# Rows split before they are squared, the first weight unit in halves, and eight products of ones at the start: a two-layer hybrid attention block on one core

## The chip, the cores and the metric

The kernel runs on one core of one Trainium2 chip. Engines are called PE (TensorE), ACT (ScalarE), DVE (VectorE), POOL (GpSimd) and SP (SyncE, which only issues loads and stores here). They run side by side, each in the order of its own program, and wait for one another by semaphores. The metric is the device time of one execution in microseconds (us), the median of the runs. "k" below counts pieces of 128 of the 1024 model dimensions.

## The reference

x has 512 tokens of 1024 numbers. Two layers run one after the other; each reads x, and adds to it.

```python
xn = rms_norm(x, attn_norm[l])           # x * rsqrt(mean(x*x) + eps) * gain
(nsa_q, kv_c, kv_s, kv_w, nsa_g, cq, ckv, k_rope_raw, gate_a, gate_b) = split_cols(xn @ w_in[l])
o_a = nsa_attention(...)                 # 8 heads: compressed, selected and window branch; keys roped
o_b = mla_attention(...)                 # 8 heads with low-rank q and kv
merged = sigmoid(gate_a) * (o_a @ nsa_w_o[l]) + sigmoid(gate_b) * (o_b @ mla_w_o[l])
x = x + merged @ w_out[l]
hn = rms_norm(x, mlp_norm[l])
x = x + square(relu(hn @ w_up[l])) @ w_down[l]
# after both layers: rms_norm(x, final_norm)
```

## The kernel before

Everything is kept transposed: a tile has 128 model dimensions on the partitions and the 512 tokens along it, so x is eight rows of 128x512. Each float32 operand of a product is split in two parts, hi (the value as float32r) and lo (the rest), and a product is three matmuls, hi·hi, hi·lo and lo·hi (`three`, lines 1375 to 1377). ACT makes the hi part (`split_hi`, line 587 for weights), DVE the lo part (`split_lo`, line 911), for some units POOL (line 487).

Weights come as units of 128x1024 (eight blocks of 128x128). SP loads them into two staging slots, a unit is split into one of two slots of `wsplit`, and PE uses it for 24 matmuls of 512 columns (8 values of k, three each). Units go through the slots in one fixed order: a unit can be split only when PE has used the unit two places before it, and a slot of the staging buffer is loaded again when its unit has been split. In each layer the first units are KC, VC, KS, V0, KW, V1, Q0 (PREFIX); KC, VC, KS and KW are products of 24 matmuls of 512 columns, V0 and V1 of 48 matmuls of 256 columns into the two S banks.

The norm is not applied to x ahead of the products. For each row ACT squares x (line 593) and writes the hi part of x times the gain (line 594); DVE adds the squares into F[2] (line 922) and writes the lo part (line 915): `square` and `norm_sum`. PE forms the mean of the squares (`mean_square`, line 1395, eight matmuls of one column), ACT takes the root (line 598), DVE the reciprocal (line 928) and a diagonal, and PE spreads it over the partitions into bank S0 (`spread`, line 1400, a float32 product that the trace shows as two passes). ACT copies that to rs (line 602), and DVE scales the products' results with it as they leave PSUM.

The order around the change is written out by hand, engine by engine:

- PE: KC (each k waits for its row), mean_square, VC with the spread ahead of k = 5, KS, then V0, which waits for rs and for its own weights, and so on.
- ACT, at the start: four loads of x on its own queue (two rows each), hi of unit 0, then for every row square and hi. At the start of the loop over layers: hi of unit 1 (VC), root; then, unit by unit of PREFIX, first the hi split of the unit two places on, then that unit's other work. Under KC that is hi of KS, the copy of rs, and `swap` of KC's tile for the rope (line 623, four activations); under VC it is hi of V0 and then copies.
- DVE, at the start: lo of unit 0, then for each row sum and lo, the cast of masks (line 941). In the loop: lo of VC, four copies of parameters (lines 1184 to 1187), the diagonal, lo of KS, two tables times rs (lines 1195, 1196), KC's rope.
- POOL: lo of V0 in each layer; at the start the load of all parameters, two memsets, and three loads of constants once x's second pair has landed.
- SP: unit 0, then, after x's third pair, unit 1; after the fourth pair, two units of the narrow kind; then all other units as slots come free.

At the end of a layer the last eight products of w_down add to x row by row, and each row's `square` and `norm_sum` for the next layer follow (n = 2l + 2). After the second layer the same rows feed the final norm: `mean_square`, `root(L * 2)`, a reciprocal (line 1350), a spread in halves (line 1773), and the output.

## Time and profile before

| | |
|---|---|
| median of 3 runs | 1552.65 us (1551.73 to 1553.31) |
| profiled execution, its own time | 1552.64 us |
| its span, first to last instruction | 1550.8 us |
| DVE, ACT, POOL busy, share of the span | 58%, 47%, 28% |
| granted clock of PE, mean | 0.994 |
| PEclk line of the page, 40 slices of the span | 9 (90% or more) in 39, 8 in the last |
| loads and stores, mean over the span | 100 GB/s |

The profiled execution is one run of the program under the hardware profiler. Its own time is the device time of that execution; the span inside it runs from the first to the last instruction. A share of busy time is an average over the span, and says nothing about a single stage: that is read from the timeline, where the bracket at the end of a row names how long the engine stood idle before the instruction and what ended that. PE's durations overlap, since matmuls are pipelined: the pace is the distance between two starts.

### The profile page before, as it was taken

The page shows a single profiled execution, that of the slowest core. Times are in us where ns is not written, and L with a number is a line of the kernel's source. Part 1 is how long each engine was busy: PE and PEld are TensorE (multiplying, and loading weights), DVE is VectorE, ACT ScalarE, POOL GpSimd, SP SyncE. Part 2 cuts the span into 40 slices and gives each one's busy share as a digit, 9 for nine tenths or more (in the row PEclk, how much of TensorE's full clock was granted, in tenths as well). Part 3 has the DMA queues.
Part 4 walks back from the last instruction along what each step waited for, and adds up shares of the span by engine and source line. Part 5 has one row for each costly group of instructions (what it writes and reads, how often), then busy time and mean ns, then how long its engine had stood idle before and what let it go on. Part 6 is the DMA issues. An engine that isn't in the chain of part 4 may idle for free.

```text
span 1550.8 us, 23233 instructions
## 1 busy us (share of the span) xinstructions
PE 1509.0 (97%) x7376; PEld 1259.9 (81%) x7376; DVE 892.3 (58%) x1551; ACT 721.3 (47%) x1312; POOL 429.5 (28%) x444
## 2 busy tenths in 40 slices
PE   6999999999999999999999999999999999999996
PEld 5888888888888888888888788787878888888885
DVE  6765755766654444535556757566675535354455
ACT  6753777874432222222366547777644212222232
POOL 1301666685010100101021036767720101010110
PEclk9999999999999999999999999999999999999998
DMA  5333212125332222323323422122352332322223
GB/s 193 109 125 127 89 68 76 42 89 172 101 95 96 95 95 95 100 93 101 101 72 134 153 79 82 56 69 64 99 171 90 97 102 96 99 95 95 95 95 109
DMA packets 43528, 155.55 MB, mean 100 GB/s; under 512 B 5312, under 2 KB 5312, under 8 KB 43424
## 3 DMA queue, kind: packets, MB, share of 16 engines
q1 hardware_dynamic: 37440, 134.23, 26.1%
q0 software_dynamic: 5408, 17.95, 3.5%
q10 hardware_dynamic: 576, 2.10, 0.4%
q8 instruction: 50, 0.82, 0.2%
q14 instruction: 54, 0.44, 0.1%
HBM read 143.78 MB, written 10.49 MB: 99 GB/s over the span
## 4 chain that ended last, share of the span: by engine, by line
PE 82%; issue 8%; DVE 3%; POOL 3%; ACT 2%; DMA 1%; DVEq 0%; POOLq 0%; ACTq 0%
PE G L1375 13%; PE G L1377 13%; PE G L1376 13%; PE O L1377 8%; PE O L1375 8%; PE O L1376 8%; PE O L1648 3%; PE T L1624 3%; PE S L1599 2%; PE T L1375 2%; PE T L1376 2%; PE T L1377 2%; POOL wsplit L487 1%; PE O L1450 1%; ACT wsplit L587 0%
## 5 line engine op out<-in xcount | busy, mean ns | idle before, releaser
L587 ACT ACTIVATE wsplit<-stage 128x1024 fp32r<-128x1024 f32 x229 | 242.3, 1058 | 610.6 <-PE G L1377 280.7
L911 DVE TENSOR_TENSOR wsplit<-stage,wsplit 128x1024 fp32r<-128x1024 f32 x181 | 262.6, 1451 | 70.8 <-ACT wsplit L587 64.1
L1375 PE MATMUL G<-xg,wsplit 128*128 128x512 f32 x592 | 238.9, 403 | 12.1 <-DVE xg L915 10.6
L580 POOL TENSOR_TENSOR F<-Y 128x512 f32<-128x512 f32 x64 | 68.4, 1069 | 637.3 <-DVE Y L1327 637.3
L1376 PE MATMUL G<-xg,wsplit 128*128 128x512 f32 x592 | 231.8, 392 | 0.0
L1377 PE MATMUL G<-xg,wsplit 128*128 128x512 f32 x592 | 231.8, 392 | 0.0
L487 POOL TENSOR_TENSOR wsplit<-stage,wsplit 128x1024 fp32r<-128x1024 f32 x48 | 116.0, 2417 | 138.3 <-ACT wsplit L587 137.9
L1118 DVE CUSTOM_DVE_ANT_0 F<-S,F 128x512 f32<-128x512 f32 x192 | 93.7, 488 | 101.8 <-PE S L1599 64.4
L1375 PEld LDWEIGHTS G<-xg,wsplit 128*128 128x128 f32 x592 | 111.7, 189 | 36.6 <-DVE xg L915 13.3
L742 ACT ACTIVATE F<-F,nmx 128x512 f32<-128x512 f32 x192 | 107.7, 561 | 64.9 <-DVE nmx L1118 63.0
L1377 PEld LDWEIGHTS G<-xg,wsplit 128*128 128x128 f32 x592 | 111.5, 188 | 24.5
L1376 PEld LDWEIGHTS G<-xg,wsplit 128*128 128x128 f32 x592 | 112.0, 189 | 20.8 <-issue 1.0
L1375 PE MATMUL G<-area,wsplit 128*128 128x512 f32 x320 | 124.7, 390 | 0.1
L1376 PE MATMUL G<-area,wsplit 128*128 128x512 f32 x320 | 124.5, 389 | 0.0
L1375 PE MATMUL O<-area,wsplit 128*128 128x512 f32 x320 | 124.5, 389 | 0.0
L1377 PE MATMUL G<-area,wsplit 128*128 128x512 f32 x320 | 124.5, 389 | 0.0
L1376 PE MATMUL O<-area,wsplit 128*128 128x512 f32 x320 | 124.5, 389 | 0.0
L1377 PE MATMUL O<-area,wsplit 128*128 128x512 f32 x320 | 124.5, 389 | 0.0
L1128 DVE TENSOR_TENSOR area_b<-T,area_b 128x512 fp32r<-128x512 f32 x192 | 92.8, 483 | 25.0 <-ACT area_b L737 22.6
L1375 PE MATMUL O<-xg,wsplit 128*128 128x512 f32 x256 | 99.6, 389 | 0.0
L1376 PE MATMUL O<-xg,wsplit 128*128 128x512 f32 x256 | 99.6, 389 | 0.0
L1377 PE MATMUL O<-xg,wsplit 128*128 128x512 f32 x256 | 99.6, 389 | 0.0
(258 smaller groups left out, 2991.3 us busy)
## 6 DMA issues: line engine op xcount, KB each, us to landing
stage<-units SPq DMA_DIRECT2D x230, 512.0 KB, 3.3
stage_n<-units_n SPq DMA_DIRECT2D x22, 512.0 KB, 3.5
gates<-Y POOLq DMA_DIRECT2D x32, 256.0 KB, 2.7
E<-gates POOLq DMA_DIRECT2D x24, 256.0 KB, 3.6
x<-x_in ACTq DMA_DIRECT2D x4, 512.0 KB, 7.2
F<-gates POOLq DMA_DIRECT2D x8, 256.0 KB, 3.8
out<-F SPq DMA_DIRECT2D x6, 256.0 KB, 2.7
rope<-tables POOLq DMA_DIRECT2D x1, 768.0 KB, 7.2
```

The costliest lines, as they stand in the source:

```text
L487: pool.tensor_tensor(wslot(u)[:, 1, :], staged(u), wslot(u)[:, 0, :], ALU.subtract)\
L580: pool.tensor_tensor(F[:, m % 2, :], Y[:, m % 2, :], Y[:, m % 2, :], ALU.mult)\
L587: act.activation(wslot(u)[:, 0, :], staged(u), ACT.Copy).then_inc(s_whin if u in SN else s_whi, 1)
L742: act.activation(prob(i, w), prob(i, w), ACT.Exp, bias=nmx[:, i % 4:i % 4 + 1], scale=-1.0, accum_out=sums[:, i % 4:i % 4 + 1]).then_inc(s ...
L911: dve.tensor_tensor(wslot(u)[:, 1, :], staged(u), wslot(u)[:, 0, :], ALU.subtract)\
L1118: dve.tensor_tensor_reduce(prob(i, w), score_tile(i), maskrow[:, S - w:S], -1.0, 1e38, ALU.add, ALU.min, nmx[:, i % 4:i % 4 + 1]).then_inc ...
L1128: dve.tensor_tensor(pt_view(slot, 1, qt), tp_view(j % 2, qt), pt_view(slot, 0, qt), ALU.subtract)\
L1375: pe.matmul(dst, a(0), b(0), start=first, stop=False)
L1376: pe.matmul(dst, a(0), b(1), start=False, stop=False)
L1377: return pe.matmul(dst, a(1), b(0), start=False, stop=last)
L1624: ins = pe.transpose(TP[j % 2][:, kt * P:(kt + 1) * P], prob(j, S)[:, kt * P:(kt + 1) * P], ident)
L1648: ins = pe.matmul(dst[:, kt * P:S], v, PT[:, slot, c, kt * S:(kt + 1) * S - kt * P], start=opens and c == 0, stop=closes(j) is not None an ...
```

## The change

- x's first two rows come as loads of one row each on ACT's queue, the other six as three pairs on SP's queue, behind the parameters (moved there from POOL's queue) and unit 0, which comes in two halves of 512 columns. Unit 1 waits for the pair of rows 4 and 5, the narrow units for the last pair, POOL's constants for the pair of rows 4 and 5.
- ACT and DVE first split all eight rows, with the two halves of unit 0 behind rows 0 and 1, then split unit 1, and only then square and add the rows. KC's first four k wait for the first half alone (`s_lofirst`), from k = 4 on for both.
- PE runs eight products of a 128x128 tile of ones with itself as soon as the ones are written.
- In every layer mean_square stands behind VC instead of behind KC, and the spread ahead of k = 5 of KS instead of VC. The splits of KS come ahead of the root and the diagonal.
- At the end of a layer DVE makes the lo part of the next layer's unit 0 in two halves, and the splits of the next layer's unit 1 (`NU + 1`) stand at the end of the loop's body instead of at its start, in the last layer too.

```diff
+WARM = 8
@@ SP
+            sp.dma_start(par_all[:, :], params).then_inc(s_params, 16)
+            sp.dma_start(stage[:, 0, 0:512], units[0][:, 0:512]).then_inc(s_wfirst, 16)
+            sp.dma_start(stage[:, 0, 512:1024], units[0][:, 512:1024]).then_inc(s_w[0], 16)
+            for i in range(1, 4):
+                sp.dma_start(x[:, 2 * i:2 * i + 2, :], x_in[:, 2 * i:2 * i + 2, :]).then_inc(s_x[i + 1], 16)
             sp.wait_ge(s_x[3], 16)
+            sp.dma_start(stage[:, 1, :], units[1]).then_inc(s_w[1], 16)
+            sp.wait_ge(s_x[4], 16)
@@ ACT, start
+            for i in range(2):
+                act.dma_start(x[:, i, :], x_in[:, i, :]).then_inc(s_x[i], 16)
...
             for m in range(KT):
+                act.wait_ge(s_x[m if m < 2 else m // 2 + 1], 16)
+                row_hi(m, par_all[:, PR_ATTN + m:PR_ATTN + m + 1])
+                if m == 0:
+                    act.wait_ge(s_wfirst, 16)
+                    act.activation(wslot(0)[:, 0, 0:512], staged(0)[:, 0:512], ACT.Copy).then_inc(s_hifirst, 1)
+                if m == 1:
+                    act.wait_ge(s_w[0], 16)
+                    act.activation(wslot(0)[:, 0, 512:1024], staged(0)[:, 512:1024], ACT.Copy).then_inc(s_whi, 1)
+            split_hi(0, 1)
+            for m in range(KT):
+                row_square(0, m)
@@ ACT, loop
-                split_hi(l, 1)
+                split_hi(l, BIG[2])
                 act.wait_ge(s_par, l + 1)
                 act.wait_ge(s_init, 2)
                 root(l * 2)
                 for u, item in enumerate(PREFIX):
                     name, i = item
-                    if u in BN and item != ("GATE", FIRST_GATE - 1):
+                    if 0 < u and u in BN and item != ("GATE", FIRST_GATE - 1):
                         split_hi(l, BIG[BN[u] + 2])
...
+                split_hi(l, NU + 1)
             root(L * 2)
@@ DVE, start
             for m in range(KT):
+                row_lo(0, m, par_all[:, PR_ATTN + m:PR_ATTN + m + 1])
+                if m == 0:
+                    dve.wait_ge(s_hifirst, 1)
+                    first_lo(0).then_inc(s_lofirst, 1)
+                if m == 1:
+                    split_rounded(dve, 0, 0)
+                    second_lo(0).then_inc(s_wlo[0], 1)
+            split_lo(0, 1)
+            for m in range(KT):
+                row_sum(0, m)
             dve.wait_ge(s_const, 48)
@@ DVE, end of a layer
+                    down(QUARTERS - 1, k, k < KT - 2)
+                    if k == KT - 2:
+                        split_rounded(dve, l, NU)
+                        first_lo(NU).then_inc(s_lofirst, 1)
+                        second_lo(NU).then_inc(s_wlo[BN[NU] % 2], 1)
                     norm_sum(l * 2 + 2, k, nextgain[:, k:k + 1])
+                split_lo(l, NU + 1)
@@ PE
+            pe.wait_ge(s_init, 1)
+            for tt in range(WARM):
+                pe.matmul(SB[0][:, 0:P], ones[:, :], ones[:, :], start=True, stop=True)
...
                     elif name == "KC":
-                        project(item, lambda k: pe.wait_ge(s_xlo, l * 16 + (k + 1)))
+                        pe.wait_ge(s_lofirst, l + 1)
+                        free(item)
+                        tile(g_tile(item)[:, :], UNIT[item], xg, rows_in)
+                    elif name == "VC":
+                        project(item)
                         pe.wait_ge(s_init, 2)
                         pe.wait_ge(s_const, 48)
                         mean_square(l * 2)
-                    elif name == "VC":
+                    elif name == "KS":
                         project(item, lambda k: spread(l * 2) if k == 5 else None)
```

`row_square` and `row_hi` are the two halves of `square`, `row_sum` and `row_lo` those of `norm_sum`; `first_lo` and `second_lo` are the lo split of columns 0 to 511 and 512 to 1023. `rows_in(k)` waits for the second half of KC's unit at k = 4 and for row k.

## Rows read from the trace of the kernel before

**Rows 1.** The page, part 1: engine busy us (share of the span) x instructions.

```profile
PE 1509.0 (97%) x7376; PEld 1259.9 (81%) x7376; DVE 892.3 (58%) x1551; ACT 721.3 (47%) x1312; POOL 429.5 (28%) x444
```

**Rows 2.** Timeline, PE at the start: start us, us, engine, line, operation, tiles, shapes.

```profile
9.74 0.80 PE L1375 MATMUL G<-xg,wsplit 128*128 128x512 f32 x1 [9.74 <-DVE xg L915]
...
10.33 0.63 PE L1376 MATMUL G<-xg,wsplit 128*128 128x512 f32 x1
10.76 0.63 PE L1377 MATMUL G<-xg,wsplit 128*128 128x512 f32 x1
...
14.15 0.39 PE L1376 MATMUL G<-xg,wsplit 128*128 128x512 f32 x1
```

**Rows 3.** Timeline, layer 0, from spread to the first product of V0.

```profile
23.72 1.02 PE L1400 MATMUL S<-F,ones 128*128 128x512 f32 x2
...
27.54 2.39 ACT L623 ACTIVATE F<-G 32x512 f32<-32x512 f32 x4 [2.16 <-DVE F L961]
...
29.95 1.06 ACT L587 ACTIVATE wsplit<-stage 128x1024 fp32r<-128x1024 f32 x1
...
31.10 2.51 POOL L487 TENSOR_TENSOR wsplit<-stage,wsplit 128x1024 fp32r<-128x1024 f32 x1 [21.16 <-ACT wsplit L587]
...
33.76 0.35 PE L1426 MATMUL S<-wsplit,xg 128*128 128x256 f32 x1 [1.49 <-POOL wsplit L487]
```

**Rows 4.** Timeline, layer 1, from KC's first product to V0's first.

```profile
774.49 0.39 PE L1375 MATMUL G<-xg,wsplit 128*128 128x512 f32 x1
...
778.35 1.06 ACT L587 ACTIVATE wsplit<-stage 128x1024 fp32r<-128x1024 f32 x1 [1.60 <-issue]
...
779.94 0.95 PE L1395 MATMUL S<-ones,F 128*128 128x1 f32 x8
780.00 1.23 DVE L911 TENSOR_TENSOR wsplit<-stage,wsplit 128x1024 fp32r<-128x1024 f32 x1 [2.48 <-ACT wsplit L587]
...
781.36 0.49 PE L1375 MATMUL G<-xg,wsplit 128*128 128x512 f32 x1 [0.48 <-DVE wsplit L911]
...
784.88 1.02 PE L1400 MATMUL S<-F,ones 128*128 128x512 f32 x2
...
794.91 0.35 PE L1426 MATMUL S<-wsplit,xg 128*128 128x256 f32 x1 [1.49 <-POOL wsplit L487]
```

**Rows 5.** DMA issues (KB each, us to landing), by window and overall; SP's timeline.

```profile
x<-x_in ACTq DMA_DIRECT2D x1, 512.0 KB, 8.4
...
stage<-units SPq DMA_DIRECT2D x1, 512.0 KB, 5.1
...
stage<-units SPq DMA_DIRECT2D x230, 512.0 KB, 3.3
...
0.76 8.93 SPq L428 DMA_DIRECT2D stage<-units  x2
```

**Rows 6.** Timeline, DVE around the end of the first norm's sums.

```profile
17.19 0.68 DVE L922 TENSOR_TENSOR F<-F 128x512 f32<-128x512 f32 x1
...
18.45 0.35 DVE L941 CAST constb<-F 128x384 bf16<-128x384 f32 x1
18.72 1.22 DVE L911 TENSOR_TENSOR wsplit<-stage,wsplit 128x1024 fp32r<-128x1024 f32 x1
...
20.07 0.17 DVE L1187 COPY par<-par_all 128x33 f32 x1
```

**Rows 7.** Timeline, the tail: ACT's last row copy and DVE's reciprocal.

```profile
1537.18 0.70 ACT L594 ACTIVATE xg<-x,nextgain 128x512 fp32r<-128x512 f32 x1
...
1539.44 0.18 DVE L1350 RECIPROCAL rc<-rc 128x4 f32<-128x4 f32 x1 [0.77 <-ACT rc L598]
```

**Rows 8.** PE at the end, timeline; windows (engines busy, PEclk, DMA, GB/s).

```profile
1535.42 0.39 PE L1377 MATMUL O<-area,wsplit 128*128 128x512 f32 x1
1538.05 1.05 PE L1395 MATMUL S<-ones,F 128*128 128x1 f32 x8 [2.25 <-DVE F L922]
...
1540.00:1541.00 1.00, 0.87 (x2) 0.78 (x3) 0.41 (x2) 0.00 (x0) 0.00 (x0) 0.50 0.00 0
```

More of the change, by code:

```diff
@@ L360, in build @@
         s_params = sem("s_params")
-        s_x = sems("s_x0", "s_x1", "s_x2", "s_x3")
+        s_x = sems("s_x0", "s_x1", "s_x23", "s_x45", "s_x67")
+        s_wfirst, s_hifirst, s_lofirst = sems("s_wfirst", "s_hifirst", "s_lofirst")
         s_w = sems("s_w0", "s_w1")
@@ L422, in load_narrow @@
                 sp.dma_start(stage_n[:, slot, :], units_n[bass.ds(n, 1)].rearrange("o p n -> (o p) n")).then_inc(s_wn[slot], 16)
-            for slot in range(2):
-                if slot == 1:
-                    sp.wait_ge(s_x[2], 16)
-                sp.dma_start(stage[:, slot, :], units[slot]).then_inc(s_w[slot], 16)
+            sp.dma_start(par_all[:, :], params).then_inc(s_params, 16)
[3 more added lines that the diff above has]
+                sp.dma_start(x[:, 2 * i:2 * i + 2, :], x_in[:, 2 * i:2 * i + 2, :]).then_inc(s_x[i + 1], 16)
             sp.wait_ge(s_x[3], 16)
+            sp.dma_start(stage[:, 1, :], units[1]).then_inc(s_w[1], 16)
+            sp.wait_ge(s_x[4], 16)
             for slot in range(2):
@@ L587, in split_hi, with row_square @@
                 act.activation(wslot(u)[:, 0, :], staged(u), ACT.Copy).then_inc(s_whin if u in SN else s_whi, 1)
-            def square(n, m, x_ready, gain):
-                act.wait_ge(s_gfree, x_ready)
+            def row_square(n, m):
                 if m >= 3:
@@ L593, in square, with row_hi @@
                 act.activation(F[:, m % 2 if m > 0 else 2, :], x[:, m, :], ACT.Square).then_inc(s_sq, 1)
+            def row_hi(m, gain):
                 act.activation(xg[:, 0, m, :], x[:, m, :], ACT.Copy, scale=gain).then_inc(s_xhi, 1)
+            def square(n, m, x_ready, gain):
+                act.wait_ge(s_gfree, x_ready)
+                row_square(n, m)
+                row_hi(m, gain)
             def root(n):
@@ L602, in spread @@
                 act.activation(rs[:, :], SB[0][:, :], ACT.Copy).then_inc(s_rs, 1)
-            for i in range(4):
-                act.dma_start(x[:, 2 * i:2 * i + 2, :], x_in[:, 2 * i:2 * i + 2, :]).then_inc(s_x[i], 16)
+            for i in range(2):
+                act.dma_start(x[:, i, :], x_in[:, i, :]).then_inc(s_x[i], 16)
             act.wait_ge(s_eps, 1)
             act.activation(nmx[:, 0:1], eps, ACT.Sqrt)
-            split_hi(0, 0)
             act.wait_ge(s_params, 16)
             for m in range(KT):
-                act.wait_ge(s_x[m // 2], 16)
-                square(0, m, GFREE0 - KT + (m + 1), par_all[:, PR_ATTN + m:PR_ATTN + m + 1])
+                act.wait_ge(s_x[m if m < 2 else m // 2 + 1], 16)
[9 more added lines that the diff above has]
+                row_square(0, m)
             with act.Fori(0, L) as l:
@@ L915, in rest, with row_sum @@
                 return dve.scalar_tensor_tensor(out_ap, full, scale, hi, ALU.mult, ALU.subtract)
-            def norm_sum(n, m, gain):
+            def row_sum(n, m):
                 dve.wait_ge(s_sq, n * KT + (m + 1))
@@ L922, in norm_sum, with row_lo, first_lo, second_lo @@
                     dve.tensor_tensor(F[:, 2, :], F[:, 2, :], F[:, m % 2, :], ALU.add).then_inc(s_sqadd, 2 if m == 1 else 1)
+            def row_lo(n, m, gain):
                 dve.wait_ge(s_xhi, n * KT + (m + 1))
                 rest(xg[:, 1, m, :], x[:, m, :], gain, xg[:, 0, m, :]).then_inc(s_xlo, 1)
+            def norm_sum(n, m, gain):
+                row_sum(n, m)
+                row_lo(n, m, gain)
+            def first_lo(u):
+                return dve.tensor_tensor(wslot(u)[:, 1, 0:512], staged(u)[:, 0:512], wslot(u)[:, 0, 0:512], ALU.subtract)
+            def second_lo(u):
+                return dve.tensor_tensor(wslot(u)[:, 1, 512:1024], staged(u)[:, 512:1024], wslot(u)[:, 0, 512:1024],
+                                         ALU.subtract)
             def norm_diagonals(n):
@@ L1181, in _ @@
                 chain.restart()
-                split_lo(l, 1)
                 dve.wait_ge(s_xlo, l * 16 + 8)
@@ L1187, in _ @@
                 dve.tensor_copy(par[:, PR_KVN:NPAR], par_all[:, bass.ds(l * NPAR + PR_KVN, NPAR - PR_KVN)]).then_inc(s_par, 1)
+                split_lo(l, BIG[2])
                 dve.wait_ge(s_par, l + 1)
@@ L1192, in _ @@
                     if u == 0:
-                        split_lo(l, BIG[2])
                         dve.wait_ge(s_rs, l * 2 + 1)
@@ L1559, in gate_ahead, with rows_in @@
                     project(("GATE", i), (lambda k: compressed_scores(i - 3, k)) if i in (3, 4) else None)
+                def rows_in(k):
+                    if k == 4:
+                        unit(UNIT["KC", 0])
+                    pe.wait_ge(s_xlo, l * 16 + (k + 1))
                 for item in PREFIX:
```

6 lines of the change are left out of this document (1 added, 5 removed).

## Prediction

> **What bounds the kernel now.** I read the page's busy shares first: PE is busy for 97% of the span [rows 1], so an edit can win only where PE stands still, and it loses wherever it makes PE stand still. Then the waits of PE, to find those places: the start, and one stop in each layer just ahead of the unit ("V", 0). Then the timeline around both.
>
> At the start the first product of KC stands at 9.74, products come 0.43 us apart (10.33, 10.76), and from 14.15 on they are fast [rows 2]. 0.43 for 512 columns is the pace of the lower of TensorE's two levels (1.2 GHz); the fast pace is 0.227 (24 products of KC from 774.49 to 779.94 [rows 4]), that of 2.4 GHz. The first 4.41 us of work were slow.
>
> The stop ahead of V0 is what I argue from. In layer 0 `spread` runs on PE at 23.72. ACT copies it to rs, DVE scales two tables and the KC tile, ACT then does its four swaps (27.54), and only after them, since ACT works in program order, the hi part of V0's weights (29.95); POOL makes the lo part (31.10, 2.51 us) and PE starts V0 at 33.76 after 1.49 us of waiting for POOL [rows 3]. From spread to V0 that is 10.04 us. In layer 1 it is 784.88 to 794.91, 10.03 us, with the same 1.49 us of waiting [rows 4]. So V0's start is tied to the spread's start, not to PE's own work: all that PE has between the two lies hidden under this chain, and the chain has no slack.
>
> **Part 1: mean_square and spread move one unit later.** Before, PE's order is KC, mean_square, VC with the spread at k = 5, KS, V0. After, it is KC, VC, mean_square, KS with the spread at k = 5, V0. ACT's order between spread and V0's split is the same after as before (spread, swap of KC, then the split under VC), and so is DVE's. So V0 starts 10.04 us after a spread that now comes later, while PE has only 9 products of KS left (2.0 us) beside the spread itself (1.0 us [rows 3]): it stands still for about 7 us instead of 1.49, in each layer.
>
> Layer 1, by rows: KC ends at 779.94 and had no waits. VC's hi split came at 778.35 after 1.60 us of ACT's loop return, its lo split at 780.00, and PE had VC at 781.36 [rows 4]. Both splits now stand at the end of the loop body, ahead of the return, so that they are done when KC ends; mean_square no longer stands between. VC: 779.94 + 24 x 0.227 = 785.39. mean_square 0.95 gives 786.34. The 15 products to the spread took 3.52 (781.36 to 784.88), so it starts at 789.86, and V0 at 799.90: 5.0 later than 794.91. (If VC still started at 781.36 it would be 6.4 later; with no cost for mean_square, 4.0. I take 5.0.)
>
> Layer 0: what comes last is the second weight unit, VC, not KC. Its load is issued when x's third pair has landed, as now. SP's second issue ends at 0.76 + 8.93 = 9.69, so it began near 9.2; the load took 5.1 us there, and 3.3 at the median of its kind [rows 5]. The constants that shared the queues now start a pair later, which helps a little; I take 4.7, near the row of that very load: 13.9 (bounds 12.5 and 14.3). KC is done before that matters: the last pair landed at 2.2 + 8.4 = 10.6 [rows 5], two row copies of 0.70 [rows 7], one row of DVE at under 1.26 (17.19 to 18.45 [rows 6]) and three products of 0.43 make 14.6 at most. From the load, 13.9: hi split to the lo split 1.15 (29.95 to 31.10 [rows 3]), 15.05. On PE: 1.36 later VC (780.00 to 781.36), 16.41; plus 5.45 and 0.95, 22.8. On DVE: split and four copies of parameters 1.52 (18.72 to 20.07 + 0.17), seven sums, each waiting for the one before, of 0.68 + an estimated 0.04, so 5.0, the cast 0.27 (18.45 to 18.72) [rows 6], and then the split of KS, 1.36 before PE may use it: 15.05 + 1.52 + 5.0 + 0.27 + 1.36 = 23.2. That is the later. Spread 26.7, V0 36.8: 3.0 later than 33.76. Bounds: 1.6 and 3.4 by the load; were the load no wait at all, ACT would still not be free of rows before 12.0, which gives 1.1. So the rows split first, the halves of KC's unit and the earlier parameters do let KC start before 9.74, but that time is spent waiting for VC and for the sums.
>
> **Part 2: the eight products of ones.** They run while PE waits for the loads and end before KC can start: the spread, one product of the same type over 512 columns, takes 1.02 [rows 3], so eight over 128 columns take 2.0 us at the fast pace and 4.1 at the slow one, from the first microseconds on. They cost nothing. If they leave the clock up, KC gains up to 2.1 us, which VC's wait (KC's end at 14.6 or less against 16.4) swallows. So 0.
>
> **Part 3: the clock.** The new 7 us gaps are a cost of their own. At the end of the kernel PE's last full product begins at 1535.42; then it waits 2.25 us, runs eight one-column products (1.05 us), waits again, and the granted clock reads 0.50 from 1540 on [rows 8]. So under 5 us with next to nothing in them sufficed once; behind the two stops of 1.49 us the page's clock line shows no fall. I expect V0 to start at the lower level in both layers. Price, from the kernel's own slow start: 4.41 us at 0.43 instead of 0.227 loses 4.41 x (1 - 0.227/0.43) = 2.1 us; V0's 48 products of 256 columns last 48 x 0.227 / 2 = 5.4 us at the fast pace, so there is room for it. The split of the second V unit needs V0's last product and ACT's later work queues behind it, so nothing behind catches up. Two layers: 4.2. Bounds: 0 (no fall) and 5.4 a layer (all of V0 at half pace).
>
> The Trainium skill ("TensorE: Matmul & The Clock Gate", the section on the HAM clock gate) says that half rate is the array's default and that activity only lifts it, so that an idle stretch returns PE to it. This trace agrees with its one fall, to 0.50. By the rule alone an empty 7 us gap falls for certain, and the sum is the one below. It is the rule that speaks against this change.
>
> **Part 4: the tail.** The splits of unit NU + 1 now end the last pass of the loop too, where nobody needs them. ACT: row copy at 1537.18 + 0.70 = 1537.88; DVE's lo split 1.15 later, 1539.03; it lasts 1.22, so the reciprocal comes at 1540.25 instead of 1539.44 [rows 7]: 0.8. What leaving the loop costs DVE was hidden in its 0.77 us of idle time there, so 0.8 to 1.6; I take 0.9. ACT's own split is over by 1537.88 + 1.06, while its root waits for mean_square, which ends at 1538.05 + 1.05 [rows 8]. The two half splits of unit NU cost DVE 0.1 or less beside PE.
>
> **Sum**, against the profiled execution's own 1552.64 (span 1550.8; the median of the runs is 1552.65, so nothing is to be shifted): 3.0 (layer 0) + 5.0 (layer 1) + 4.2 (clock) + 0.9 (tail) = 13.1, giving **1565.7 us**.
>
> **Rivals.**
> - *The clock holds through the gaps.* The sum without 4.2: 1561.5. For it: the clock held through every stop up to 1.5 us, and eight small products stood in the one gap after which it fell. Against it: 7 us of nothing is more than that gap. Chance 0.12.
> - *The clock also falls between KC and VC in layer 0.* KC may end 2 to 3 us before VC's weights. VC then loses 2.1, of which 0.4 is hidden under DVE's path: 1567.4. Chance 0.08.
> - *Some of the delay is caught up behind V0.* Later stops (PE waited 0.48 us for a split in layer 1's VC, [rows 4]) shrink if their producers are not late with V0. Against it: the ropes and splits behind V0 hang on the same spread. If half of V0's delay (3.0 + 5.0 + 4.2) came back: 1565.7 - 6.1 = 1559.6. Chance 0.05.
> - *Faster.* V0 would have to be ready when KS ends. Place: the wait before V0; it decides if the split of V0 stands ahead of ACT's four swaps. Then KS would end at 23.2 + 5.45 + 1.0 = 29.7 in layer 0 (4.1 before today's V0) and at 786.34 + 6.45 = 792.8 in layer 1 (2.1 before), no clock would fall, and with 0.9 for the tail it would be 1547.3. For it: the start really has idle PE time of 9.74 us to give. Against it: the split at 29.95 is behind the swaps [rows 3], and the diff leaves that order. Chance 0.03.
> - *The early rows do no good and no harm*, the start's gain balancing both layers: within 0.2%. The bounds leave no room for it (least sum 1.1 + 4.0 + 0.8 = 5.9). Chance 0.02.
>
> **How the numbers follow.** The forecast itself has 0.70. Low end: no fall and an early load, 3.0 - 1.4 + 5.0 + 0.9 = 8.5 less 1 for catching up, 1560.0. High end: late load 3.4, 5.0, 4.2, tail 1.6 and VC slow too 1.7: 15.9, 1568.5. The difference that can be told from none is about 0.2%, 3.1 us. Faster: 0.03. Within 0.2%: the last rival and a corner of the third, 0.03. Slower: 0.94.
>
> **What would show it.** In the trace after: spread's product inside KS, some 3 us later in layer 0 and 5 in layer 1; 10.0 us from it to V0's first product; PE waiting near 7 us for POOL's split in each layer; granted clock 0.50 at V0's first products, which then stand twice as far apart as its last; KC starting before 9 us but VC not before 15; DVE's reciprocal of the tail 0.8 to 1.6 later against PE's last product. I am wrong if V0's split comes less than 9 us after the spread, if the wait at V0 stays under 3 us, or if layer 0's V0 starts before 33.8.

## The result, and the profile after

The changed kernel takes 1565.24 us at the median of six runs (1563.47 to 1568.79), the kernel before 1552.60 (1551.54 to 1553.31, six runs): a ratio of 1.0084, 95% interval 1.0074 to 1.0094. The profiled execution of the changed kernel took 1565.79 us, its span is 1564.0 against 1550.8, so 13.2 us are to be found in the trace. A second profile of the same kernel (experiment e9 below) has a span of 1563.4; it matters, because it divides the same loss quite differently.

PE is busy for 97% of the span as in [rows 1]; the waits of PE (engine, tile and line, what was waited for: us in total, times, longest) name the loss at once:

```profile
PE S L1474 <- POOL wsplit L492: 13.8, 2, 6.9
...
PE T L1420 <- DVE wsplit L931: 2.4, 1, 2.4
```

V0's first product (line 1474 now) waits twice for POOL's split, 6.9 us each, where it waited 1.49 twice [rows 3, 4]. One more stop of 2.4 us is new; it stands in layer 0, ahead of KS. Layer 0 on PE (start, duration, line, operation, and in brackets the idle time before it and what ended it) answers to [rows 2, 3]:

```profile
7.18 0.79 PE L1420 MATMUL G<-xg,wsplit 128*128 128x512 f32 x1 [2.39 <-DVE wsplit L953]
...
15.51 0.39 PE L1420 MATMUL G<-xg,wsplit 128*128 128x512 f32 x1
...
20.95 0.95 PE L1440 MATMUL S<-ones,F 128*128 128x1 f32 x8
24.29 0.80 PE L1420 MATMUL T<-xg,wsplit 128*128 128x512 f32 x1 [2.40 <-DVE wsplit L931]
24.89 0.63 PE L1421 MATMUL T<-xg,wsplit 128*128 128x512 f32 x1
...
30.55 1.02 PE L1445 MATMUL S<-F,ones 128*128 128x512 f32 x2
...
40.55 0.55 PE L1474 MATMUL S<-wsplit,xg 128*128 128x256 f32 x1 [6.92 <-POOL wsplit L492]
```

KC starts 2.6 us earlier than before and VC follows it without a stop. What was gained is lost ahead of KS, and lost again in KS itself, whose products stand 0.42 apart (24.89 to 25.31) instead of 0.227. The other engines in the same stretch (ACT, POOL, and last DVE's split of KS's weights):

```profile
21.93 1.06 ACT L592 ACTIVATE wsplit<-stage 128x1024 fp32r<-128x1024 f32 x1 [2.40 <-DMA stage<-units]
...
31.61 0.60 ACT L613 ACTIVATE rs<-S 128x512 f32<-128x512 f32 x1 [8.47 <-PE S L1445]
34.36 2.39 ACT L642 ACTIVATE F<-G 32x512 f32<-32x512 f32 x4 [2.16 <-DVE F L1002]
36.77 1.06 ACT L592 ACTIVATE wsplit<-stage 128x1024 fp32r<-128x1024 f32 x1
...
37.92 2.49 POOL L492 TENSOR_TENSOR wsplit<-stage,wsplit 128x1024 fp32r<-128x1024 f32 x1 [26.44 <-ACT wsplit L592]
...
23.01 1.22 DVE L931 TENSOR_TENSOR wsplit<-stage,wsplit 128x1024 fp32r<-128x1024 f32 x1 [1.85 <-ACT wsplit L592]
```

Read downwards, the three ACT rows from 31.61 on and the POOL row are the chain of [rows 3] unchanged: copy of the spread, swaps, V0's hi part, V0's lo part; 10.00 us from the spread (30.55) to V0 (40.55), 10.04 before. The first row and the last are the new ones: KS's weights were not there until 21.93, and DVE stood idle for 1.85 us until ACT had split them.

Layer 1 on PE, against [rows 4]:

```profile
781.33 0.49 PE L1420 MATMUL G<-xg,wsplit 128*128 128x512 f32 x1
...
786.89 0.39 PE L1420 MATMUL G<-xg,wsplit 128*128 128x512 f32 x1
...
792.33 0.95 PE L1440 MATMUL S<-ones,F 128*128 128x1 f32 x8
793.14 0.49 PE L1420 MATMUL T<-xg,wsplit 128*128 128x512 f32 x1
...
796.69 1.02 PE L1445 MATMUL S<-F,ones 128*128 128x512 f32 x2
...
806.69 0.55 PE L1474 MATMUL S<-wsplit,xg 128*128 128x256 f32 x1 [6.89 <-POOL wsplit L492]
```

From KC's start V0 comes 25.36 us later, 20.42 before: 4.94 more, and again 10.00 behind its spread.

The clock, by stretches (window, its length, then the busy time of PE, PEld, DVE, ACT and POOL, each with its count of instructions, then the granted clock of PE, the DMA share and GB/s):

```profile
22.00:24.00 2.00, 0.00 (x0) 0.00 (x0) 0.99 (x1) 1.14 (x2) 0.00 (x0) 0.83 0.08 33
24.00:30.00 6.00, 5.71 (x13) 4.47 (x14) 1.02 (x3) 0.00 (x0) 0.00 (x0) 0.50 0.28 90
...
36.00:40.00 4.00, 0.00 (x0) 0.00 (x0) 1.98 (x3) 3.54 (x6) 2.08 (x1) 0.62 0.01 2
40.00:44.00 4.00, 3.45 (x17) 3.48 (x18) 3.15 (x5) 3.00 (x5) 0.41 (x1) 0.52 0.36 131
...
804.00:806.00 2.00, 0.00 (x0) 0.00 (x0) 0.94 (x2) 1.60 (x3) 1.95 (x1) 0.74 0.02 4
806.00:812.00 6.00, 5.31 (x25) 5.34 (x26) 4.78 (x6) 4.97 (x8) 0.54 (x1) 0.52 0.34 102
```

The clock falls in three places ahead of the tail: in the 2.4 us without products ahead of KS, and in both gaps ahead of V0. Each time the first products behind the gap run at the lower of the two levels (1.2 GHz, 0.50).

One more reading needs the kernel before. In each of its layers there is a fall that has nothing to do with the change, at the end of 24 matmuls of one column each (`c_mean_squares`, line 1517; they run from 86.16 to 88.89 here). First the kernel before, then the kernel after at the same place of the program:

```profile
88.00:89.00 1.00, 1.00 (x11) 1.00 (x11) 0.68 (x1) 0.07 (x1) 0.00 (x0) 1.00 0.01 4
89.00:92.00 3.00, 3.00 (x13) 2.61 (x13) 0.20 (x1) 2.92 (x7) 0.00 (x0) 0.54 0.00 0
```

```profile
96.00:98.00 2.00, 2.00 (x18) 2.00 (x18) 0.68 (x1) 1.02 (x4) 0.00 (x0) 1.00 0.00 0
98.00:100.00 2.00, 2.00 (x10) 1.63 (x10) 0.19 (x1) 1.95 (x4) 0.00 (x0) 1.00 0.00 0
```

PE is busy throughout in both, but in the kernel before it ran at 0.50 there, and in this execution of the kernel after it did not. Over the 13 profiles of this case the fall is there in 11 of 26 layers, always at this place of the program; that the small products cause it was not tested.

Put together, as the distance of the same products in the two traces (each entry is what the shift grew by; the sums are the growth of the last reciprocal's start, 1539.44 before):

| stretch | forecast | profile after | second profile (e9) |
|---|---|---|---|
| start to V0, layer 0 | 3.0 | 6.8 (33.76 to 40.55) | 2.8 (to 36.52) |
| V0's slow products, layer 0 | 2.1 | 1.5 | 2.6 |
| behind them, to the end of layer 0 | 0 | -1.4 | -0.4 |
| KC to V0, layer 1 | 5.0 | 4.9 | 4.8 |
| V0's slow products, layer 1 | 2.1 | 2.2 | 2.6 |
| behind them, to the last full product | 0 | -1.4 | -0.3 |
| tail, last full product to the reciprocal | 0.9 | 0.6 | 0.6 |
| sum | 13.1 | 13.2 | 12.7 |

The tail answers to [rows 7, 8]; PE, then DVE:

```profile
1548.05 0.39 PE L1422 MATMUL O<-area,wsplit 128*128 128x512 f32 x1
...
1551.49 1.23 DVE L931 TENSOR_TENSOR wsplit<-stage,wsplit 128x1024 fp32r<-128x1024 f32 x1 [0.20 <-ACT wsplit L592]
1552.63 0.17 DVE L1395 RECIPROCAL rc<-rc 128x4 f32<-128x4 f32 x1
```

The reciprocal stands behind a split that nobody uses, 4.58 behind the last full product instead of 4.02.

### The profile page after: what moved, and what is told of

The parts are those of the page before. It is cut to its first block, busy times and chain, and to the rows that moved or that the text cites. A ratio compares the mean times of both kernels' runs of the same rounds, so it can differ in the third digit from the quotient of the medians.

```text
span 1564.0 us, 23265 instructions
## 1 busy us (share of the span) xinstructions
PE 1515.2 (97%) x7392; PEld 1267.3 (81%) x7392; DVE 895.7 (57%) x1555; ACT 723.5 (46%) x1314; POOL 428.8 (27%) x443
## 4 chain that ended last, share of the span: by engine, by line
PE 79%; issue 10%; DVE 4%; POOL 3%; ACT 2%; DMA 1%; DVEq 0%; POOLq 0%; SPq 0%; ACTq 0%
PE G L1420 13%; PE G L1421 13%; PE G L1422 13%; PE O L1422 8%; PE O L1421 8%; PE O L1420 8%; PE T L1681 3%; PE O L1705 3%; PE S L1656 2%; PE T L1420 1%; POOL wsplit L492 1%; PE T L1422 1%; PE T L1421 1%; PE O L1498 1%; DVE F L1350 1%
```

## Experiments

Theory T: V0's start is tied to the spread by ACT's order, so moving the spread moves V0, and all else of the change is worth little. Rival R1: the rest of the change (loads, rows, tail) makes the loss. Rival R2: it is mostly the clock.

**e1, the order alone.** The kernel before with mean_square and the spread one unit later, and KS's splits ahead of the root and the diagonal; loads, rows and tail as they were.

```diff
@@ ACT
+                split_hi(l, BIG[2])
...
-                    if u in BN and item != ("GATE", FIRST_GATE - 1):
+                    if 0 < u and u in BN and item != ("GATE", FIRST_GATE - 1):
@@ DVE
+                split_lo(l, BIG[2])
...
-                        split_lo(l, BIG[2])
@@ PE
+                    elif name == "VC":
+                        project(item)
                         pe.wait_ge(s_init, 2)
                         pe.wait_ge(s_const, 48)
                         mean_square(l * 2)
-                    elif name == "VC":
+                    elif name == "KS":
                         project(item, lambda k: spread(l * 2) if k == 5 else None)
```

> The kernel before with only the order changed: mean_square behind VC, the spread in KS, KS's splits ahead of root and diagonal. Loads, rows, halves, products of ones and tail as before. T (V0's start hangs on the spread through ACT's order): spread about 30.0 and V0 about 40.0 in layer 0 (6.3 later than before), V0 6.4 later in layer 1, each with about 7 us of PE waiting for POOL's split, and V0's first products at the lower clock level: 1565 to 1568 us. R1 (the loss comes from the rest of the change: loads, rows, tail): within 2 us of 1552.6. R2 (the clock is most of it, the wait little): V0 within 2 us of its old place, about 1556.

1566.45 us (1566.28 to 1567.42), ratio 1.0091 [1.0075, 1.0108]. V0 in both layers:

```profile
40.02 0.55 PE L1427 MATMUL S<-wsplit,xg 128*128 128x256 f32 x1 [6.89 <-POOL wsplit L487]
...
808.32 0.55 PE L1427 MATMUL S<-wsplit,xg 128*128 128x256 f32 x1 [6.89 <-POOL wsplit L487]
```

V0 is 6.3 us later than before in layer 0; in layer 1 it loses 6.2 more between KC and V0 (its start is 13.4 later in all). The stops are 6.89, and V0's products are slow again behind them (1.8 and 1.7 us lost). The order alone costs as much as the whole change: T stands. R1 falls.

**e2, the order put back.** The kernel after with mean_square behind KC and the spread in VC again.

```diff
-                    elif name == "VC":
-                        project(item)
                         pe.wait_ge(s_init, 2)
                         pe.wait_ge(s_const, 48)
                         mean_square(l * 2)
-                    elif name == "KS":
+                    elif name == "VC":
                         project(item, lambda k: spread(l * 2) if k == 5 else None)
```

> The changed kernel with only the order put back: mean_square behind KC and the spread at k = 5 of VC. T: the stops ahead of V0 shrink from 6.9 to 1.5 us in both layers; in layer 0 PE waits about 5 us for the sums ahead of mean_square instead, V0 near 35.3 (1.5 later than the kernel before), in layer 1 V0 0.5 to 0.9 earlier relative to KC's start than before, tail 0.6 later: 1553.5 to 1557 us. R1: within 3 us of the changed kernel's 1565.

1555.93 us (1554.71 to 1557.15), ratio 1.0026 [1.0016, 1.0035]. V0's stop is back at 1.50, and 9 of 13 us are gone. The rest stands at the start: mean_square now waits 5.27 us for the last of the seven sums and runs at 20.40. Rows split before they are squared bring the mean of the squares later, so in the old order the early KC is worth nothing. V0 starts at 37.45 in layer 0, 2.1 later than the 35.3 expected: the clock fell over that stop, and VC's first products, from 22.12 on, stand 0.43 apart up to 25.68 (granted clock 0.51 in 22 to 26). The time is what T expects, and again it is against R1: the rest of the change costs 3.3 us in this order.

**e3, V0's hi part ahead of the swaps.** The kernel after, with V0's hi split right behind the root on ACT.

```diff
                 root(l * 2)
+                split_hi(l, BIG[3])
                 for u, item in enumerate(PREFIX):
                     name, i = item
-                    if 0 < u and u in BN and item != ("GATE", FIRST_GATE - 1):
+                    if 1 < u and u in BN and item != ("GATE", FIRST_GATE - 1):
```

> The changed kernel with ACT making the hi part of V0's weights right behind the root, ahead of spread copy and the four swaps. T with a chain behind it (KW's split hangs on the same rope chain, 14.1 us from spread to KW's first product in the kernel before): the 6.9 us stop at V0 goes, a stop of about 5 us appears at KW in both layers, 1558 to 1564 us. Rival (the stop is V0's own and nothing else is late): both stops go with their slow products, about 1548 us, better than the kernel before.

1562.65 us (1561.11 to 1566.54), ratio 1.0072 [1.0054, 1.0089]. V0 starts without a stop (32.07 and 798.01). The next unit, KW, now has the stop, 5.12 in layer 0 and 5.10 in layer 1:

```profile
43.09 0.80 PE L1421 MATMUL T<-xg,wsplit 128*128 128x512 f32 x1 [5.12 <-DVE wsplit L932]
```

In layer 0 the clock also fell inside KS, behind a stop of 1.07 us (its products are slow from 25.86 to 28.85). So it is not one split in a bad place: the whole chain behind the spread is late, and the first unit that can't overtake it stands still. My "faster" rival (1547.3 us if V0's split stood ahead of the swaps) had counted on V0 alone.

**e4, the gap filled.** The kernel after, with 28 products of a 128x128 tile of ones into S1 ahead of V0.

```diff
+                        if i == 0:
+                            for tt in range(28):
+                                pe.matmul(SB[1][:, 0:P], ones[:, :], ones[:, :], start=True, stop=True)
```

> The changed kernel with 28 products of ones (about 6 us) on PE in the gap ahead of V0, into bank S1, which V0 starts anew. T with its clock term: V0 starts where it did (spread + 10.0), but at the full pace from its first product, so 1.5 us less in layer 0 and 2.2 in layer 1, as V0's products in the changed kernel's profile lost that: 1561 to 1563 us. R2 (the clock is most of the loss): 1557 or less. R3 (the clock does not matter there): within 0.5 us of the changed kernel.

1565.17 us at the median (1561.66, 1564.43, 1566.06, 1565.90), ratio 1.0083 [1.0067, 1.01]. The profiled execution is the fastest of them, 1561.66. In it the clock holds (granted clock is the third figure from the end):

```profile
36.33 0.36 PE L1474 MATMUL S<-wsplit,xg 128*128 128x256 f32 x1 [0.66 <-POOL wsplit L492]
```

```profile
30.00:36.00 6.00, 5.66 (x51) 5.47 (x49) 2.07 (x4) 5.38 (x9) 2.33 (x1) 1.00 0.00 1
36.00:42.00 6.00, 5.67 (x47) 5.71 (x48) 4.80 (x6) 4.96 (x7) 0.18 (x1) 1.00 0.35 106
```

Idle time is what takes the clock down at V0, and V0's products at full pace are worth what the table says, in that execution. The median does not show it: it lies no lower than the unchanged kernel's, as R3 has it. There is also a wait of 1.05 us per layer further on (for a split of POOL's, at 378 and 1144) that the kernel after lacks. The record has each execution's mean granted clock: 0.996 in the profiled one, 0.994, 0.993 and 0.991 in the other three, so in those the clock was down for longer. An estimate from this: 0.002 to 0.005 of 1560 us is at most 3.1 to 7.8 us of lost time, against the 2.8 to 4.4 by which they are slower. That is enough to lose the 3.7 us again; in which places it was down is not shown. As for R2: the clock is a part, and even without its fall at V0 the profiled execution is 9 us slower than before.

**e5, the narrow loads out of the way.** Where did layer 0's extra 3.8 us come from? The kernel after, with the two narrow loads issued by ACT and not by SP ahead of KS's load.

```diff
@@ SP
-            for slot in range(2):
-                sp.dma_start(stage_n[:, slot, :], units_n[slot]).then_inc(s_wn[slot], 16)
@@ ACT, behind split_hi(0, 1)
+            for slot in range(2):
+                act.dma_start(stage_n[:, slot, :], units_n[slot]).then_inc(s_wn[slot], 16)
```

> The kernel after, with one edit: the two narrow loads are issued from ACT's queue behind its first splits, and no longer from SP's queue ahead of the loop that issues the loads of the weight units. Question: why KS began at 24.29 in layer 0 where 23.2 was forecast, and why its products then stood 0.43 apart up to the spread at 30.55. Theory L (KS's own weights land late because their load stands behind the two narrow ones in SP's queue; PE's 2.4 us stop that follows lets the clock fall): KS's split on ACT comes at 20.3 to 21 instead of 21.93, KS starts at 22.2 to 23, the stop is under 1.5 us, KS's products stand 0.23 apart, the spread comes at 25.7 to 27 and V0 at 35.7 to 37 instead of 40.55; time 1560 to 1562. Rival S (the chain of seven sums on DVE ends last, as I put it in the forecast): KS starts at 23.2 at the earliest whatever the load does; about 1 us is gained, the clock may still fall; 1563 to 1565. Rival Q (loads share the memory, so that a load issued elsewhere delays KS's as much): no change, 1565.

1564.57 us (1562.98 to 1565.27), ratio 1.0084 [1.0069, 1.0099].

```profile
23.83 0.50 PE L1420 MATMUL T<-xg,wsplit 128*128 128x512 f32 x1 [0.65 <-DVE wsplit L931]
...
38.98 0.55 PE L1474 MATMUL S<-wsplit,xg 128*128 128x256 f32 x1 [6.92 <-POOL wsplit L490]
```

Theory L was right on the load: it now took 7.3 us from its issue at 11.18, so it was there by 18.5 instead of 21.86, and nobody waits for it. The narrow loads not only left its queue, they were also issued later (from 13.28 on, 10.66 before), and this run doesn't tell the two apart. But issuing the two loads cost ACT 1.99 us ahead of its squares, and the chain of sums came later with them:

```profile
16.59 5.47 DVE L942 TENSOR_TENSOR F<-F 128x512 f32<-128x512 f32 x7 [1.00 <-ACT F L595]
...
22.56 1.21 DVE L931 TENSOR_TENSOR wsplit<-stage,wsplit 128x1024 fp32r<-128x1024 f32 x1
```

In the kernel after the sums begin at 14.98. Here they end last, as rival S has it: DVE splits KS at 22.56, KS starts at 23.83, 0.46 earlier than in the profile after, V0 1.57 earlier, and the clock still falls, at KS's fifth product (granted clock 0.50 in 25 to 28), though no stop ahead of KS is longer than 0.65. The total moved by no more than the runs scatter.

**e6 and e10, without the eight products of ones.** They take part in no result.

```diff
-            pe.wait_ge(s_init, 1)
-            for tt in range(WARM):
-                pe.matmul(SB[0][:, 0:P], ones[:, :], ones[:, :], start=True, stop=True)
```

> The kernel after, without the eight products of ones (left out; they take part in no result). Theory W0 (they are hidden and leave nothing behind: in the profile after they end at 4.8, KC starts at 7.18 and its products still stand 0.43 apart): KC starts at 7.18, products 0.43 apart to about 12.9, all else as after; 1565 within 2 us. Rival W1 (they bring the clock up earlier than it would come without them): KC's products stay 0.43 apart longer, to about 15 or into VC, VC ends 1 to 2 us later; sums on DVE do not care, so KS and V0 stay: 1565 to 1567. Rival W2 (they hold PE's queue or the ones' buffer up): KC earlier than 7.18, time 0.5 or more below.

1563.91 us (1562.21 to 1567.34), ratio 1.0088 [1.0074, 1.0103]. KC starts at 7.04, its products 0.43 apart to 12.75, as with the products. But V0 in layer 0 came at 36.04, 4.5 us ahead of the profile after, which none of the theories had: KS's load was there at 20.13 and KS started at 22.51. Either the products of ones do harm, or that load varies from one execution to the next. So the unchanged kernel was profiled again, and this one too.

**e9, the kernel after once more**, no edit.

> The kernel after, unchanged, for a second profile of its start. Question: in the profile after, the split of KS's weights on ACT waited for its load until 21.93 and KS began at 24.29; with other loads ahead of it (narrow loads elsewhere) or without the products of ones, it was 21.04 and 20.13, KS at 23.83 and 22.51. Theory D (the landing of KS's load varies from execution to execution by more than 1.5 us, and layer 0's term with it): KS's split at 20 to 21.5 here, KS's start at 22.5 to 23.9, spread at 26 to 28 if the clock holds, V0 10.0 us behind it; single times spread over 4 us or more. Theory P (it is a property of the kernel): 21.7 to 22.2 and 24.0 to 24.5 again, V0 at 40.3 to 40.8.

1566.08 us (1564.39 to 1569.63), ratio 1.0097 [1.0081, 1.0112]. PE and ACT in layer 0:

```profile
22.98 0.50 PE L1420 MATMUL T<-xg,wsplit 128*128 128x512 f32 x1 [0.20 <-DVE wsplit L931]
...
26.52 1.02 PE L1445 MATMUL S<-F,ones 128*128 128x512 f32 x2
...
36.52 0.55 PE L1474 MATMUL S<-wsplit,xg 128*128 128x256 f32 x1 [6.89 <-POOL wsplit L492]
...
20.61 1.06 ACT L592 ACTIVATE wsplit<-stage 128x1024 fp32r<-128x1024 f32 x1 [1.06 <-DMA stage<-units]
```

Theory D. The same program had KS's weights 1.3 us earlier, no stop worth the name ahead of KS, no fall of the clock there, and V0 4.03 earlier. By the DMA view the load took 8.9 us from its issue at 11.61, against 10.0 from 11.86. Yet the execution was no faster, since its clock fell in other places:

```profile
34.00:37.00 3.00, 0.48 (x2) 0.52 (x3) 0.95 (x4) 2.74 (x5) 2.37 (x1) 0.50 0.01 3
37.00:42.00 5.00, 5.00 (x26) 5.00 (x25) 4.59 (x5) 4.00 (x6) 0.00 (x0) 0.50 0.41 124
...
94.00:96.00 2.00, 2.00 (x11) 2.00 (x11) 0.00 (x0) 1.65 (x5) 0.00 (x0) 0.50 0.00 0
```

V0 is slow for longer (to 42.4, 2.6 us lost), and the fall at `c_mean_squares` that the first profile was spared is here, in both layers.

> The kernel after without the eight products of ones (left out; no result rests on them), a second time, beside the unchanged kernel on the same chip. Theory D (the 4.5 us by which its V0 came earlier in layer 0 the first time were the landing of KS's load in that execution): median within 1.5 us of the unchanged kernel's, intervals that overlap. Theory W (the products of ones delay the start or bring the later fall of the clock): 2 us or more below it, V0 near 36 again.

1565.06 us (1563.68 to 1566.72), ratio 1.0085 [1.0071, 1.0099]: 1.0 us below the unchanged kernel, intervals that overlap. V0 stands at 36.00, as theory W has it, but the unchanged kernel's stands at 36.52 now. KC starts at 7.18 here, so the 7.04 of e6, which W2 would have explained, does not return either. The products of ones neither gain nor lose what these runs can tell. They may do something that I had not expected: in four of the seven profiles with them (e2, e3, e5, e9) KC began at the upper level (in e9 its second and third product stand 0.23 apart), and the clock fell 0.5 to 2 us later; in the other three, in both profiles of this kernel without them, and in the four of the kernel before and its variants, KC was slow from its first product. In e9 that gained 1.1 us at KC's sixth product (8.36 against 9.47), and lost it again before VC (16.38 against 15.51).

**e11, the spread nine products earlier.** The kernel after, one number changed.

```diff
-                        project(item, lambda k: spread(l * 2) if k == 5 else None)
+                        project(item, lambda k: spread(l * 2) if k == 2 else None)
```

> The kernel after, with one number changed: the spread runs at k = 2 of KS instead of k = 5, nine products earlier. If V0's start is the spread's start plus 10.0 us: in layer 1 the spread comes 9 x 0.227 = 2.04 us earlier (794.65 against KC at 781.33; the scaled diagonal it needs is ready at 794.58), V0's stop shrinks from 6.89 to 4.85, in layer 0 by 2.04 or, where KS's products are slow, by up to 3.8; the clock still falls. 1565.2 - 2 x 2.04 = 1561.1, 1559 to 1562. If the clock no longer falls in the shorter stop, 2.2 less in that layer: down to 1557. If PE's own work behind KS is the bound: no change.

1560.45 us (1558.47 to 1563.08), ratio 1.0058 [1.0044, 1.0071].

```profile
36.32 0.55 PE L1474 MATMUL S<-wsplit,xg 128*128 128x256 f32 x1 [4.88 <-POOL wsplit L492]
...
800.66 0.55 PE L1474 MATMUL S<-wsplit,xg 128*128 128x256 f32 x1 [4.88 <-POOL wsplit L492]
```

The stop went from 6.89 to 4.88 (4.85 forecast), V0 still starts 10.1 us behind its spread in layer 1 (790.55; 10.5 in layer 0, where the spread itself runs at the lower clock), and the clock still falls ahead of it. This is the plainest evidence for T: one number moves the spread, and the stop moves with it. In layer 0 the clock fell ahead of KS too, behind a stop of 1.31 us (0.54 in 23.2 to 26).

**e7, the same idea on the kernel before.** If V0 hangs on the spread, the kernel before leaves something too.

```diff
-                        project(item, lambda k: spread(l * 2) if k == 5 else None)
+                        project(item, lambda k: spread(l * 2) if k == 3 else None)
```

> The kernel before, with one number changed: the spread runs at k = 3 of VC instead of k = 5, six products earlier. If V0's start hangs on the spread's start by a fixed 10.0 us (theory T), the spread comes 6 x 0.227 = 1.36 us earlier in layer 1, and in layer 0 as much or less, V0's stop shrinks from 1.49 to 0.13, in both layers: 1552.6 - 2.7 = 1549.9. If the spread's operand (root and diagonal behind mean_square) is not there at k = 3, PE waits at the spread instead, and the time is 1552 to 1553. If the stop behind V0 grows by what is gained (the chain of swaps and splits behind V0's), under 1 us is gained.

1548.46 us (1547.42 to 1550.08, eleven runs) against 1551.66 for the kernel before in the same series: 0.9980 [0.9971, 0.9989]. It beats both kernels.

```profile
31.94 0.36 PE L1426 MATMUL S<-wsplit,xg 128*128 128x256 f32 x1 [0.17 <-POOL wsplit L487]
...
791.08 0.35 PE L1426 MATMUL S<-wsplit,xg 128*128 128x256 f32 x1 [0.16 <-POOL wsplit L487]
```

The stops of 1.49 shrink to 0.17 and 0.16 (0.13 forecast). The 0.5 us beyond the forecast 2.7 are not settled; in its trace KC starts 0.48 earlier, and the fall at `c_mean_squares` is missing in layer 0.

**e8, both at once on the kernel before**: e7's edit, and V0's hi split ahead of the swaps. (It stands behind the copy of the spread, not right behind the root as in e3.)

```diff
-                    if u in BN and item != ("GATE", FIRST_GATE - 1):
+                    if u != 1 and u in BN and item != ("GATE", FIRST_GATE - 1):
                         split_hi(l, BIG[BN[u] + 2])
                     if u == 0:
                         spread(l * 2)
+                        split_hi(l, BIG[3])
...
-                        project(item, lambda k: spread(l * 2) if k == 5 else None)
+                        project(item, lambda k: spread(l * 2) if k == 3 else None)
```

> The kernel before, with two edits: the spread at k = 3 of VC instead of k = 5, and the hi part of V0's weights split on ACT right behind the root, ahead of the four swaps. By T V0's stop (1.49 in each layer) goes altogether and the stop that the earlier split uncovers at KW (5.1 in each layer where the spread stands in KS) is small, since the spread is 6 products earlier and the chain 5.4 us shorter than there: 1552.6 - 3.0 = 1549.6, at best 1549. Rival: KW's weights, split behind the swaps, come 1 to 2 us late in each layer, and the time is 1550.5 to 1553.

1553.54 us (1551.17 to 1559.02, twelve runs), ratio 1.0015 [1.0007, 1.0024]: a miss. V0 starts without a stop at 31.65, KW waits 0.16, and then Q0 pays:

```profile
51.36 0.58 PE L1376 MATMUL G<-xg,wsplit 128*128 128x512 f32 x1 [2.15 <-DVE wsplit L912]
```

```profile
51.00:55.00 4.00, 3.64 (x9) 2.88 (x10) 3.73 (x5) 3.93 (x8) 0.00 (x0) 0.58 0.39 135
```

In layer 1 the stop is as long, and the clock holds:

```profile
813.46 0.49 PE L1376 MATMUL G<-xg,wsplit 128*128 128x512 f32 x1 [2.13 <-DVE wsplit L912]
```

```profile
811.00:817.00 6.00, 3.87 (x19) 3.05 (x18) 5.73 (x7) 5.70 (x10) 1.25 (x1) 1.00 0.28 86
```

V0's split can't run before VC has freed its slot (26.41, behind an idle 2.85 us of ACT), so KC's swaps behind it run at 27.49, where they run at 25.70 in e7 and at 27.54 before. All ropes and splits behind them stay where they were, Q0 starts at 51.36 (51.44 before), and the stop that V0 lost has gone there; in layer 0 it took the clock down as well. The time lies 0.5 above the rival's range (1550.5 to 1553), and the unit is another than it named.

## Why the prediction was right and where it was not

**The chain (part 1's premise): right.** 10.0 us from the spread to V0 in both layers of both profiles, stops of 6.89 to 6.92 where "about 7" was forecast, e1 moves V0 by the order alone and e11 by the spread alone.

**Layer 1's 5.0: right.** 4.9 and 4.8 measured. The 6.4 given in brackets, for VC not started earlier, is what e1 shows (6.2), as it lacks the earlier split of VC.

**Layer 0's 3.0: the step that failed, for the profiled execution.** I let the sums end last, with KS at 23.2, and never priced KS's own load. It binds: ACT stood waiting for it in both profiles of the kernel after (2.40 and 1.06 us), while the sums ended at 20.45 and the copies of parameters behind them at 21.16; with 1.28 from DVE's split to KS (23.01 to 24.29) KS would have started at 22.44 had its load been there, which is an estimate. In e6 and e10 too DVE had finished its copies and waited for this load (0.47 and 0.64 us), and KS came at 22.51 and 22.47; the sums end last in e5 alone. SP issued that load at 11.86, behind three others of 512 KB in its queue, and it landed 10.0 us later, where [rows 5] show 3.3 at the median of its kind. From 26.0 (22.5 and 3.5 to the spread) to 30.55 it is 4.5 us: 1.8 by the load, 2.7 by KS at the lower clock. By e5 it is the narrow loads ahead of it that delay it: 7.3 us without them, 8.5 to 10.0 in the eight profiles that have them there.

That the late load also made the clock fall is not shown. Of the eight profiles of the kernel after and its variants with KS behind mean_square, the clock fell ahead of KS or inside it in four, behind stops of 0.65 (e5), 1.07 (e3), 1.31 (e11) and 2.40 us, and held in the other four, behind 0.20 (e9), 0.42 (e4), 0.72 (e6) and 1.24 us (e10).

In e9 the load came at 20.61 and mean_square kept PE until 22.78; KS starts at 22.98, the spread at 26.52, V0 at 36.52 (23.2, 26.7 and 36.8 forecast). There the term is 2.8, and 3.0 fits by another cause than the one I gave. The bounds of 1.6 to 3.4, taken from VC's load alone, were too narrow.

The Trainium skill ("DMA: Bandwidth & Descriptors", section "Issuing engines are not separate DMA queues") says that loads issued by different engines run on the same DMA engines and interleave there. e5 agrees as far as it goes: the narrow loads, now on ACT's queue, did not come faster by it; they took 9.5 us at their median instead of 8.7.

**The clock, 4.2: right in kind, 3.7 and 5.2 in size.** Both gaps took it down in both profiles, and the rival in which it holds is out. The forecast took its price from the 4.41 us of the slow start; by the traces a fall at V0 costs 1.5 to 2.6. Not foreseen: it also fell in the 2.4 us ahead of KS. I had drawn the line between 1.49 us (no fall) and under 5; the rival of a fall in layer 0 was put between KC and VC, where there was no stop at all, since VC's load landed at 12.75 and not at 13.9.

**Behind V0, 0: wrong, -2.8 in the profile after, -0.7 in e9.** I had argued that nothing behind V0 catches up. Little does: Q0's stop shrinks from 0.48 to 0.24, 0.4 to 0.7 us a layer with smaller ones. The rest is not catching up. The kernel before loses 1.5 us a layer to the fall at `c_mean_squares`, of which 0.8 comes back, when the fall is missing, as a wait for DVE a little later; the first profile of the kernel after has no such fall, the second has it in both layers. I had read only the page's clock line, one figure for 39 us, which shows nothing of a fall of 3; the stretch 89 to 92 at 0.54 stood in the trace when the forecast was made. So the prediction's "one fall" in the kernel before is a misreading: there are three, one in each layer and the one at the end.

The Trainium skill ("TensorE: Matmul & The Clock Gate", section "What's actually happening") says that how many products run cold differs between runs of one kernel. The two profiles agree: V0's slow products in layer 0 are 15 in the first and 28 in the second. There are three falls before the tail in the first and five in the second, at other places, and the spans are 0.6 us apart.

**Products of ones, 0: right**, by e6 and e10, though perhaps not idle: in four of seven profiles with them, and in none of six without, KC began at the upper level for a moment. **Tail, 0.9: 0.6**, below its bounds of 0.8 to 1.6, by the very DVE split: it starts 3.44 behind the last full product where 3.61 was forecast, and the reciprocal follows it by 1.14 instead of 1.22.

So the time of 1565.7 came out of a sum in which, in the profiled execution, one term was 3.8 too small and another 2.8 too large: that they cancel is luck. In e9 no row of the table is off by more than 0.5, but there too the clock's two rows are 1.0 too small together and the two rows behind V0 0.7 too large. One slip did not touch the result: the terms of the low end, 3.0 - 1.4 + 5.0 + 0.9, make 7.5 and not 8.5, so it belongs at 1559.1 and not at 1560.0.

## What to carry to other kernels

When one instruction on PE feeds a chain through three other engines, the place of that instruction in PE's order is worth its full distance, product for product, as long as PE ends up waiting for the chain: here six products earlier take 1.3 us off the stop in each layer (e7), and a unit later costs 4.8 to 6.3 us (the kernel after in layer 1, and e1). Take a split ahead of that chain only if the chain itself gets shorter; otherwise the stop moves on to the next unit that hangs on it (e3, e8). And price each load in a start by what is queued with it, and read two executions before believing a single term of a few us: in the two profiles of the kernel after the sum was steady within 1 us while its terms moved by four.

## What the runs showed of the hardware

- The length of a stop did not decide alone whether the clock fell. It fell over every stop of 4.88 us or more ahead of V0, in both layers (seven profiles), and held over the 1.49 to 1.50 us there (the kernel before, e2). Ahead of Q0 in e8 it fell over 2.15 us in layer 0 and held over 2.13 in layer 1 of the same execution. Ahead of KS, behind eight one-column products, it fell with stops of 0.65 (e5, one ahead of those products and one behind them) and 1.31 us (e11), and held with 1.24 (e10).
- It also fell without any stop, at the end of 24 one-column products during which the profile shows PE busy throughout (0.54 in 89 to 92 of the kernel before). Whether that place falls differs from one execution to the next.
- The column of the granted clock does not show the slow start: in the kernel after it reads 1.00 from 7 to 13 us, while KC's products stand 0.43 apart, the pace of the lower level.
- Loads of 512 KB on SP's queue took from 3.3 us (the median, [rows 5]) to 10.0 us from issue to landing, the longest at the start, behind three others; the landing of KS's load moved by 1.3 us between two executions of one program.
